# The first modulation of a two-layer decoder trunk, in two feature halves with weight quarters between them

**Trace summary.** One profiled execution on the slowest core, in us unless ns is written; L12 is line 12 of the kernel. 1 busy time (PEld: TensorE's weight loads), 2 busy tenths in 40 slices (PEclk: granted clock), 3 DMA queues, 4 the chain that ended last, 5 costly groups with the idle time before them and its releaser, 6 DMA issues.

```text
span 1631.8 us, 23369 instructions
## 1 busy us (share of the span) xinstructions
PE 1536.1 (94%) x7413; PEld 1278.6 (78%) x7413; DVE 1383.3 (85%) x1625; ACT 1128.2 (69%) x1422; POOL 29.4 (2%) x38
## 2 busy tenths in 40 slices
PE   3888899999999976999999999999999999999996
PEld 2787777888798765888888888888888888888884
DVE  6898677888666755989989989999999999999997
ACT  2565554444456656788788788788888788888785
POOL 1000000000000000000000000000000000000000
PEclk8899889999989997999999999999999999999998
DMA  9986388999734435999999999999999999999980
GB/s 348 383 287 194 110 306 296 323 336 331 248 105 156 142 103 182 359 367 373 360 367 371 361 369 369 360 369 368 365 367 367 363 371 364 361 373 367 363 328 27
DMA packets 224812, 500.13 MB, mean 306 GB/s; under 512 B 16594, under 2 KB 16852, under 8 KB 224756
## 3 DMA queue, kind: packets, MB, share of 16 engines
q1 hardware_dynamic: 219360, 485.55, 83.4%
q0 software_dynamic: 3600, 12.17, 1.9%
q10 hardware_dynamic: 1796, 1.71, 0.3%
HBM read 496.47 MB, written 2.89 MB: 306 GB/s over the span
## 4 chain that ended last, share of the span: by engine, by line
PE 80%; DVE 11%; ACT 5%; issue 3%; DMA 1%; DVEq 0%; ACTq 0%; SPq 0%
PE PS L1387 25%; PE PS L1389 24%; PE PS L1388 24%; PE PS L1392 4%; DVE w_lo L877 4%; PE PS L1698 2%; ACT w_hi L525 2%; DVE area L937 1%; DMA raw<-in_ada_w 1%; DVE grow L937 1%; DVE area L979 1%; DVE hT_lo L1318 1%; ACT L525 1%; ACT xn L545 1%; DVE area L1024 0%
## 5 line engine op out<-in xcount | busy, mean ns | idle before, releaser
L877 DVE TENSOR_TENSOR w_lo<-raw,w_hi 128x1024 fp32r<-128x1024 f32 x604 | 723.4, 1221 | 121.9 <-ACT w_hi L525 107.1
L525 ACT ACTIVATE w_hi<-raw 128x1024 fp32r<-128x1024 f32 x604 | 626.6, 1057 | 251.8 <-PE PS L1389 245.8
L1387 PE MATMUL PS<-w_hi,hT_hi 128*128 128x512 f32 x1280 | 511.1, 399 | 23.4 <-DVE area L979 8.2
L1389 PE MATMUL PS<-w_hi,hT_lo 128*128 128x512 f32 x1280 | 503.0, 393 | 0.0
L1388 PE MATMUL PS<-w_lo,hT_hi 128*128 128x512 f32 x1280 | 502.7, 393 | 0.0
L1387 PEld LDWEIGHTS PS<-w_hi,hT_hi 128*128 128x128 f32 x1280 | 243.4, 190 | 80.2 <-DVE w_lo L877 13.4
L1389 PEld LDWEIGHTS PS<-w_hi,hT_lo 128*128 128x128 f32 x1280 | 242.8, 190 | 52.1
L1388 PEld LDWEIGHTS PS<-w_lo,hT_hi 128*128 128x128 f32 x1280 | 243.8, 191 | 49.3 <-issue 0.2
L877 DVE TENSOR_TENSOR w_lo<-area,w_hi 128x1024 fp32r<-128x1024 f32 x224 | 265.9, 1220 | 17.0 <-ACT w_hi L525 11.8
L525 ACT ACTIVATE w_hi<-area 128x1024 fp32r<-128x1024 f32 x224 | 233.2, 1061 | 31.0 <-PE PS L1389 30.8
L1387 PE MATMUL PS<-w_hi,sT_hi 128*128 128x512 f32 x560 | 222.6, 398 | 0.9 <-DVE sT_lo L1204 0.9
(11 more groups left out here) (212 smaller groups left out, 1105.2 us busy)
## 6 DMA issues: line engine op xcount, KB each, us to landing
raw<-in_moe_w SPq DMA_DIRECT2D x448, 512.0 KB, 5.4
area<-in_moe_w SPq DMA_DIRECT2D x224, 512.0 KB, 5.6
raw<-in_ada_w SPq DMA_DIRECT2D x96, 512.0 KB, 5.9
raw<-in_ffn_w SPq DMA_DIRECT2D x84, 512.0 KB, 5.0
raw<-in_w_in SPq DMA_DIRECT2D x56, 512.0 KB, 5.4
raw<-in_w_out SPq DMA_DIRECT2D x16, 512.0 KB, 3.4
grow<-in_ada_b POOLq DMA_DIRECT2D x4, 512.0 KB, 7.7
area<-in_norm_g POOLq DMA_DIRECT2D x4, 512.0 KB, 9.0
```

What stands on the lines that cost most here:

```text
L525: nc.scalar.activation(w_hi[:, w % SPLIT, :], src, ACT.Copy).then_inc(sem("hi_ready"), 1)
L877: nc.vector.tensor_tensor(w_lo[:, w % SPLIT, :], src, w_hi[:, w % SPLIT, :], ALU.subtract).then_inc(sem("raw_used"), 1)
L1387: nc.tensor.matmul(dst, a_hi, b_hi, start=start, stop=False, skip_group_check=True)
L1389: return nc.tensor.matmul(dst, a_lo, b_hi, start=False, stop=stop, skip_group_check=True)
```

**Old kernel.**

| | us |
|---|---|
| median of 3 runs (lowest, highest) | 1636.75 (1632.74, 1638.09) |
| the profiled execution, its own time | 1633.56 |
| its span in the trace | 1631.8 |
| TensorE matmul busy | 1536.1 (94%) |
| VectorE busy | 1383.3 (85%) |
| ScalarE busy | 1128.2 (69%) |
| data moved | 500.13 MB, mean 306 GB/s |
| VectorE low parts of raw (L877) | 604 of 1.221 us |
| VectorE modulation sums into area (L937) | 140 of 0.749 us |

**Computes.**

```python
mod = c_act @ ada_w[i] + ada_b[i]                    # (1, 1024) @ (1024, 6144)
sh1, sc1, g1, sh2, sc2, g2 = jnp.split(mod, 6, axis=-1)
h = rmsnorm(x, norm_g[i, 0]) * (1.0 + sc1[:, None]) + sh1[:, None]   # (1, 256, 1024)
proj = h @ w_in[i]                                   # (1024, 3592)
aq, ak, av, mq, mk, mv, mo, mi, mf = jnp.split(proj, IN_SPLITS, axis=-1)
...                                                  # attention heads, mLSTM heads, w_out
x = x + g1[:, None] * rmsnorm(y, norm_g[i, 1])
h = rmsnorm(x, norm_g[i, 2]) * (1.0 + sc2[:, None]) + sh2[:, None]
y = swiglu(...) if i % 2 == 0 else moe_swiglu(...)   # layer 0 dense, layer 1 eight experts
x = x + g2[:, None] * rmsnorm(y, norm_g[i, 3])
```

**Change tried.** The first modulation is taken in two halves of the features: pieces 0 and 2 give the lower half (feature blocks 0 to 3 of shift and scale), pieces 1 and 3 the upper. In each half VectorE sums one piece and TensorE multiplies the other directly from raw, one column wide. Between the halves come four projection quarters that need only the first half of hT: quarters 0 and 1 of pieces aq and ak. So the first eight steps of layer 0 are (0,0), (0,1), (1,0), (1,1), (0,2), (0,3), (1,2), (1,3). The modulation quarters that went beside steps 3 to 26 go beside steps 4 to 27. Steps of the small gate work move by one or two in both layers. The rows of the relative bias are made on four partitions by one product, and the store repeats them.

```diff
+STEPS = [[(0, 0), (0, 1), (1, 0), (1, 1), (0, 2), (0, 3), (1, 2), (1, 3)] + [(n, q) for n in range(2, 7) for q in range(4)],
+         [(n, q) for n in range(7) for q in range(4)]]
+
+EARLY = (SPLIT, AHEAD)
...
-ADA_STEPS = {4: (3, 8), 5: (7, 12)}
+ADA_STEPS = {4: (4, 9), 5: (8, 13)}
+
+
+
+ADA_HALVES = ((0, 2), (1, 3))
...
-    for n in range(4):
-        for q in range(4):
+    for q in range(4):
+        for n in ADA_HALVES[0]:
             yield ("ada", 0, n), q
     for l in range(L):
-        for s in range(4 * len(W_IN)):
-            if l == 0 and 0 <= s - AHEAD < len(ADA_BESIDE):
-                n, q = ADA_BESIDE[s - AHEAD]
+        for s, (piece, part) in enumerate(STEPS[l]):
+            if l == 0 and s == EARLY[0]:
+                for q in range(4):
+                    for n in ADA_HALVES[1]:
+                        yield ("ada", 0, n), q
+            if l == 0 and 0 <= s - EARLY[0] < len(ADA_BESIDE):
+                n, q = ADA_BESIDE[s - EARLY[0]]
                 yield ("ada", 0, n), q
-            yield ("in", l, s // 4), s % 4
+            yield ("in", l, piece), part
...
-            pool.dma_start(scratch[:, :, :].rearrange("h p n -> p h n"), brows).then_inc(sem("bias_stored"), 16)
+            pool.dma_start(scratch[:, :, :], brows.unsqueeze(1).to_broadcast([H, P, 384])).then_inc(sem("bias_stored"), 16)
...
-            nc.scalar.activation(brows, PS[:, 4:8, 0:384], ACT.Copy).then_inc(sem("bias_rows_copied"), 1)
+            nc.scalar.activation(brows, PS[0:H, 3, 0:384], ACT.Copy).then_inc(sem("bias_rows_copied"), 1)
...
             def mixer(l):
-                for s in range(4 * len(W_IN)):
-                    n, q = divmod(s, 4)
-                    if q == 3 and W_IN[n - 1][0] in ("aq", "ak", "av", "mv"):
-                        evacuate(l, n - 1)
-                    if s == 9:
+                for s, (n, q) in enumerate(STEPS[l]):
+                    for name in ("aq", "ak", "av", "mv"):
+                        if s == STEPS[l].index((PIECE[name], 3)) + SPLIT:
+                            evacuate(l, PIECE[name])
+                    if s == 11:
                         log_forget(l)
                     for half in range(2):
                         if s == 4 * (PIECE["mq"] + half) + 7:
...
                         nc.scalar.activation(acol[:, :, 4:8], acol[:, :, 4:8], ACT.Exp, scale=-1.0).then_inc(sem("floor_ready"), 1)
                     if s == 25:
                         silu_conv(l, 0)
-                    if s >= AHEAD:
+                    if s >= EARLY[l]:
...
-            ahead(("in", 0, 0))
-            split_turned(lambda k: modA[:, 0, k:k + 1], lambda k: modcol[:, k:k + 1], FRONT, ("ada_taken", 4))
+            plan_quarter(("in", 0, STEPS[0][0][0]), STEPS[0][0][1])
+            split_turned(lambda k: modA[:, 0, k:k + 1], lambda k: modcol[:, k:k + 1], START, ("ada_taken", 2), (0, 1))
+            for n, q in STEPS[0][1:EARLY[0]]:
+                plan_quarter(("in", 0, n), q)
+            split_turned(lambda k: modA[:, 0, k:k + 1], lambda k: modcol[:, k:k + 1], START, ("ada_taken", 4), (2, 3))
             mixer(0)
...
-                    if s == 8:
+                for s, (n, q) in enumerate(STEPS[l]):
+                    if s == 10:
                         gate_rows_in(l)
-                    if s == 11:
+                    if s == 12:
                         gate_chain(l)
                     if s == 15:
                         dve.wait_ge(sem("gate_cols"), l + 1)
...
                         for m, (_, at) in ADA_STEPS.items():
                             if s == at:
                                 ada_take(m)
-                        if 0 <= s - AHEAD < len(ADA_BESIDE):
-                            ada_sum(0, *ADA_BESIDE[s - AHEAD])
+                        if 0 <= s - EARLY[0] < len(ADA_BESIDE):
+                            ada_sum(0, *ADA_BESIDE[s - EARLY[0]])
...
-            for n in range(4):
-                for q in range(4):
-                    ada_sum(0, n, q)
-                if n == 0:
-                    relative_bias()
+
+            def summed_beside(half, q):
+
+
+                dve.wait_ge(sem("ada_direct"), 4 * half + q + 1)
+                nc.vector.memset(small[:, 57:58], 0.0).then_inc(sem("raw_used"), 1)
+
+            def mod_half(half):
+
+                dve.wait_ge(sem("ada_halves"), half + 1)
+                for n in ADA_HALVES[half]:
+                    c = slice(4 * n, 4 * n + 4)
+                    ins = nc.vector.tensor_tensor(modcol[:, c], PS[:, MOD_BANK[half], c], colT[:, 1, c], ALU.add)
+                after(ins)
+                k = slice(4 * half, 4 * half + 4)
+                nc.vector.scalar_tensor_tensor(modA[:, 0, k], modcol[:, 8 + k.start:8 + k.stop], 1.0, colT[:, 0, k], ALU.add, ALU.mult
+                                               ).then_inc(sem("ada_taken"), 2)
+
+            relative_bias()
+            for q in range(4):
+                ada_sum(0, ADA_HALVES[0][0], q)
+                summed_beside(0, q)
+                if q == 2:
                     lambda_sums()
                     for i in range(NT):
                         normalise(i)
             dve.wait_ge(sem("cols_ready"), 1)
-            dve.wait_ge(sem("ada_summed"), 4)
-            mod_columns(0, 0, 4, 5)
-            mod_scale(0, 0).then_inc(sem("ada_taken"), 4)
-            ahead(("in", 0, 0))
-            split_turned()
+            mod_half(0)
+            plan_quarter(("in", 0, STEPS[0][0][0]), STEPS[0][0][1])
+            split_turned((0, 1))
+            for n, q in STEPS[0][1:EARLY[0]]:
+                plan_quarter(("in", 0, n), q)
+            for q in range(4):
+                ada_sum(0, ADA_HALVES[1][0], q)
+                summed_beside(1, q)
+            mod_half(1)
+            split_turned((2, 3))
...
+            def ada_direct(half, q):
+
+
+                n = ADA_HALVES[half][1]
+                r = RAW_AT[("ada", 0, n), q]
+                pe.wait_ge(sem(f"raw_loaded{r % RAW}"), 16 * (r // RAW + 1))
+                v = raw_slot(r, False)
+                for j in range(2):
+                    k = 2 * q + j
+                    for f in range(4):
+                        ins = mm(PS[:, MOD_BANK[half], 4 * n + f:4 * n + f + 1], v[:, j, f * P:(f + 1) * P], cact[:, k:k + 1],
+                                 k == 0 and f == 0, k == KT - 1)
+                ins.then_inc(sem("ada_direct"), 1)
...
-                if s == 3:
+                if l == 0 and s < EARLY[0]:
+                    ada_direct(1, s)
+                if l == 0 and s == EARLY[0] - 1:
+                    ada_reduce(ADA_HALVES[1][0]).then_inc(sem("ada_halves"), 1)
+                if s == 5:
                     small_rows(l, PS[0:2 * H, 7, 0:S])
-                if s == 4:
+                if s == 6:
...
-                    if n == 0:
+                    if n == 0 or (l == 0 and n == 1):
...
-            for h in range(H):
-                ins = mm(PS[:, 4 + h, 0:384], relb[:, h, :], onehot)
-            ins.then_inc(sem("bias_rows"), 1)
-            turn("xn_ready", (1, 2), FRONT)
+            mm(PS[0:H, 3, 0:384], lamc[0:N_BUCKETS + 1, 4:4 + H], onehot).then_inc(sem("bias_rows"), 1)
+            pe.wait_ge(sem("cact_ready"), 1)
+            for q in range(3):
+                ada_direct(0, q)
             pe.wait_ge(sem("rows_loaded"), 16 * 6)
+            for t, n in ((0, 128), (1, 112), (2, 10)):
+                ins = nc.tensor.transpose(PS[:, 2, t * P:t * P + n], tabs[0:n, t, :], ident[0:n, 0:n])
+            ins.then_inc(sem("cols_turned"), 1)
+            turn("xn_ready", (1, 2), START)
+            ada_direct(0, 3)
+            ada_reduce(ADA_HALVES[0][0]).then_inc(sem("ada_halves"), 1)
             pe.wait_ge(sem("bias_rows_copied"), 1)
-            for t, n in ((0, 128), (1, 112), (2, 10)):
-                ins = nc.tensor.transpose(PS[:, 4, t * P:t * P + n], tabs[0:n, t, :], ident[0:n, 0:n])
-            ins.then_inc(sem("cols_turned"), 1)
-            for n in range(4):
-                ada_reduce(n).then_inc(sem("ada_summed"), 1)
             mixer(0)
```

More of the change, by code:

```diff
@@ L250, in trunk @@
         lamrow = part(9728, 8, DH)
-        brows = part(0, H, 384)
-        relb = area[0:N_BUCKETS + 1, 2048:2560].rearrange("p (a b) -> p a b", a=H)
+        brows = area[0:H, 0:384]
         lamp = part(2560, 4, DH)
@@ L324, in trunk @@
         FRONT, SIDES = (0, 1, 2, 3), (0, 1, 6, 7)
+        START = (0, 1, 4, 7)
+        MOD_BANK = (5, 6)
         den = PS[:, 5, 384:392]
@@ L581, in split_mixed, with split_turned @@
                     ins.then_inc(sem("hT_hi_done"), 1)
-            def split_turned(scale, bias, banks, taken=None):
+            def split_turned(scale, bias, banks, taken=None, blocks=range(4)):
                 if taken is not None:
                     act.wait_ge(sem(taken[0]), taken[1])
-                for b in range(4):
+                for b in blocks:
                     turns[0] += 1
@@ L620, in _ @@
```

(23 more changed lines are left out.)

**Outcome.** Slower: a run takes 2.0% more time than it did.

The changed kernel takes 1666.95 us (median of 4 runs, 1663.38 to 1668.81), the kernel before 1635.28 us (1632.74 to 1638.09). The ratio is 1.0195, 95% interval [1.017, 1.0219]: 32 us slower, where 1627.5 us was predicted. The profiled execution has a span of 1664.8 us.

A forecast was written before the change was run, and what follows sets the result against it. It took the start as bound by the first modulation with DMA saturated, and 100 to 140 us by VectorE. An 8 to 11 us lead, less 1 us for transfers, carried through to 1627.5 us, range 1620 to 1634 us.

The forecast's parts named there:

- side loads: Transfers at the kernel's start other than the 524 KB quarters; included, without a size of their own, in the about 38 us.
- the term for the transfers: Before the second half: the twentieth quarter must land, twelve more after the eighth at 1.37 us each, about 38 us.
- late transfers: Strongest contrary case: every step waits for a quarter, gate chain costs TensorE 3 us per layer; 1640 us; slower chance 0.06.
- the change takes 12.2 us from VectorE: First modulation: eight of sixteen quarters leave VectorE, two sum instructions of 0.76 us each, 12.2 us.
- TensorE pays in a stretch where it has room: First modulation: TensorE takes the eight quarters as thin matmuls where it works 1.08 of 5 us.
- The first matmul of the projection: Start of the projection: eight quarters needed, the eighth landed at 21 us, first matmul at 26 to 28 us.
- as the prediction feared (up to 3 us a layer): Both layers: gate chain one step later while its TensorE reader stays; in the contrary case 3 us per layer.
- lead of 8 to 11 us: Projection start: four of 28 steps done near 45 us, giving 8 to 11 us in VectorE's order.
- step four: First step needing the second half: begins near 45 us, after transfers to about 38 us and about 6.5 us more.
- The stretch that VectorE limits: From 100 to 140 us VectorE works 19.19 and 19.58 of 20 us; its limit carries the lead on.
- the transfers could have fed the plan: DMA engines, run ahead of the consumers, can feed the lead, but only just; 1 us taken off.
- The 6.5 us for what follows the second half's last quarter: After the second half's transfers: sums, modulation and split, about 6.5 us, compared with 7.3 us before the change.

**Why the prediction was wrong.**

The prediction was 1627.5 us, 8 us faster than before; the change as measured takes 1666.95 us, 32 us slower, and the runs split that in three.

**The main cause is the store of the bias rows, 16 to 18 us (give or take 5 by the intervals).** The prediction reckoned the transfers as quarters of 524 KB at 1.37 us with "side loads", as if the side transfers cost their bytes. The change also made the relative bias on 4 partitions and let the store repeat each row 128 times: same bytes, but the outermost dimension of the transfer fell from 128 to 4. This store took 37.0 us in place of 7.7 us. While it ran, the DMA share fell to 0.24 of the 16 engines, about four engines' worth. By the Trainium skill, DMA: Bandwidth & Descriptors, section Rules for kernel authors, an outermost dimension smaller than 16 confines a DMA to at most that many engines; the trace's 0.24 agrees. The weight queue stood nearly still beside it: 34 GB/s in all where 382 GB/s had flowed, and a modulation quarter that landed 39.5 us after its issue. That each weight quarter has a part on the engines of the store and waits for it there would explain this; no trace here splits the traffic by engine, so that link is argued.

That the store is the cause is shown by exchange, in both directions. With the store from 128 partitions again and all else of the change kept, the kernel took 1650.4 us; from 16 partitions, still repeating each row 32 times, 1649.47 us, with a store of 10.7 us. The store alone, put into the kernel before, made it 22 us slower (1657.08 against 1634.66 us). The step that failed: the term for the transfers (twenty quarters landed by about 38 us, "side loads" included) had no price for this store at all. With the store mended these quarters were all issued by 34.9 us, in the changed kernel only by 58.3 us. The prediction did name late transfers as the way to a slower kernel, but without this store and at 1640 us, and it gave a slower kernel a chance of 0.06.

**The second cause is that TensorE's help was waited for, about 8.5 us (4 to 13 us).** The prediction said the change takes 12.2 us from VectorE and that TensorE pays in a stretch where it has room. TensorE had room, but not in time: a quarter multiplied directly took it 3.5 us in the first half, against 1.54 us for the sum on VectorE that it replaces, and in the second half each stood behind a projection quarter, so that VectorE, which frees the slots in order, worked 1.54 us and waited 3.12 us. With the store mended VectorE waited 26.9 us in eight waits for these matmuls, more than twice the 12.2 us saved. Not all of that was lost by them: with all sums on VectorE it still waited 3.5 and 1.1 us in the first half for quarters to land. The first matmul of the projection came at 38.0 us, where 26 to 28 us was estimated (32.8 us even with all sums on VectorE), and the second modulation at 59.35 us. With all sums back on VectorE and the store mended, the kernel took 1639.1 us; its ratio to the kernel before fell from 1.0086 to 1.0034, and the second modulation came at 49.92 us, 9.4 us sooner. The second step that failed: the thin matmuls were counted by TensorE's busy share in one stretch (1.08 of 5 us, from 35 to 40 us) and not by their place in its order, nor by their own length.

**The rest, 5.6 us (0.34% [0.19%, 0.49%]), belongs to the halves and the new order of steps**, the only parts of the change still in that kernel apart from the mended store and the shorter making of the bias rows. No run divides it. In its trace the sums beside the steps begin 4.6 us later than before (55.11 against 50.47 us). Of these 4.6 us VectorE works 1.1, mostly the fourth low part, and is idle 3.5 us more (20.5 for 17.0 us), as it now waits twice for column sums, modulation and split.

Later VectorE waits 2.5 and 3.0 us for high parts that ScalarE makes, which it did not do there before. The wait of 2.5 us is 1.1 us or less in the other kernels with the new order; here it follows on 5 us in which TensorE worked at a granted clock of 0.50, after it had stood idle for 8.2 and 2.5 us. The wait of 3.0 us stands just ahead of the gate chain in every traced kernel with the new order of steps, 3.04 or 3.05 us each time: the new order puts a copy out of PSUM and the gates' logarithm back to back in ScalarE's order, 3.4 us ahead of that high part. So the small gate work that the change moved by one or two steps has a price in the traces, as the prediction feared (up to 3 us a layer), but through ScalarE and VectorE and not through a reader on TensorE. What it costs in the kernel's time no run measured.

What the traces do show is that the premise under the gain fails here: four projection quarters done early gave no lead in a stage that VectorE limits. When the sums beside the steps begin, VectorE has the same 24 quarters to sum as before and only one low part (1.22 us) fewer to make, and it comes to that point later. The prediction's lead of 8 to 11 us "in VectorE's order" put the first step that needs the second half (step four) at 45 us; even without any direct matmul it began at 55.1 us, since VectorE must make four low parts and sum for 12.4 us behind the first modulation.

**What held.** The stretch that VectorE limits hands a shift on almost whole: at the scaling of the attention heads the changed kernel is 34.2 us late and the kernel with the mended store 15.4 us, where the spans differ by 33.0 and 16.5 us. And the transfers could have fed the plan: with the store mended the DMA share was 1.05 from 30 to 45 us, and with all sums on VectorE thirteen sum instructions of the second half ran without a gap. The 6.5 us for what follows the second half's last quarter held as well: with the store mended, 6.3 us passed from VectorE's last wait for a direct quarter (over at 58.22 us) to the first sum beside the steps (64.54 us).

**What to carry to other kernels.**

Price a side transfer by how it is laid out and by what it runs beside, not by its bytes alone: here the same 768 KB took 7.7 us from 128 partitions and 37.0 us from 4, and the weight queue all but stood still meanwhile. A small edit that rides along with a large one needs its own line in the sum. When work moves to an engine with room, look at where it stands in that engine's order and who waits for it; a wait of 3.1 us for 1.5 us of saved work is a loss however idle the helper was on average. Where one engine limits the next stage, only time that this engine gains counts, and a stage cut in two pays its closing waits twice.

**What was not expected of the hardware.**

- At a DMA share of 0.24 to 0.25, four engines' worth, 34 to 36 GB/s flowed in all, some 9 GB/s for each engine's worth, while at full share 382 flow, some 24 each. The store itself moved 768 KB in 37.0 us, 21 GB/s. The store on 4 partitions also made 512 packets more (software queue: 4112 against 3600), as many as it has rows; on 16 partitions the count is 3600 again.
- In the changed kernel the granted clock reads 1.00 from 0 to 45 us, yet TensorE keeps a slow pace: sixteen one-column records took 3.57 us at 10.62 us, as long as the 3.58 us at 57.45 us, where the clock reads 0.50; later, at 1.00, their period is 1.68 us. In the kernel before, sixteen such records took 2.13 us at 28.12 us, after TensorE had been busy without a break from 20 us on. In these traces the reading at the start of a run says little about the pace; the instructions' own lengths do.
